# Eight fp32 identity matmuls written as transposes, and an unused tile 8 floats smaller

### What is the reference?

```python
def forgetting_attention(q, k, v, f_logit):
    seq = q.shape[1]
    log_f = jax.nn.log_sigmoid(f_logit.astype(jnp.float32))
    cum = jnp.cumsum(log_f, axis=1).transpose(0, 2, 1)
    scale = HEAD_DIM ** -0.5
    outs = []
    for i in range(seq // Q_BLOCK):
        q0, q1 = i * Q_BLOCK, (i + 1) * Q_BLOCK
        qb, kb, vb = q[:, q0:q1], k[:, :q1], v[:, :q1]
        s = jnp.einsum("bqhd,bkhd->bhqk", qb, kb, preferred_element_type=jnp.float32) * scale
        s = s + cum[:, :, q0:q1, None] - cum[:, :, None, :q1]
        ...
```

### What was edited?

The eight calls of plain fp32 matmul with cumx as the stationary and the identity as the moving operand become calls of transpose, with the same output, the same input and the same identity. The unused tile "level" becomes 40 floats per partition instead of 48, so every tile that is allocated behind it starts 32 bytes lower in each partition.

```diff
-        sb("level", [P, 48])
+        sb("level", [P, 40])
...
                 for j in range(H1 // 2):
                     for t in range(NT):
                         off = (j % 2) * SEQ + t * P
-                        ins = pe.matmul(bank[4 + j // 2][0:D1 + 1, off:off + P], cumx[:, t, j, :], ident[:], start=True, stop=True)
+                        ins = pe.transpose(bank[4 + j // 2][0:D1 + 1, off:off + P], cumx[:, t, j, :], ident[:])
                 ins.then_inc(did("m_cumT"), 1)
```

### What does the profiler show before the change?

One profiled execution on the slowest core, in us unless ns is written; L12 is line 12 of the kernel. 1 busy time (PEld: TensorE's weight loads), 2 busy tenths in 40 slices (PEclk: granted clock), 3 DMA queues, 4 the chain that ended last, 5 costly groups with the idle time before them and its releaser, 6 DMA issues.

```text
span 1230.6 us, 16182 instructions
## 1 busy us (share of the span) xinstructions
PE 1219.0 (99%) x6422; PEld 1045.6 (85%) x6422; DVE 787.6 (64%) x936; ACT 617.4 (50%) x786; POOL 74.3 (6%) x123
## 2 busy tenths in 40 slices
PE   8999999999999999999999999999999999999998
PEld 7888888998888888899999888888888888888887
DVE  4756536897756655687777665654678756655545
ACT  5544436665544443655623444444457765454433
POOL 1000002002000000400001000000013100000000
PEclk9999999999999999999999999999999999999999
DMA  8997755451688774554201488876275437887740
GB/s 272 318 281 240 244 188 167 168 177 58 189 260 241 247 257 136 187 165 156 103 1 43 130 272 266 242 239 206 102 255 193 166 91 242 255 251 232 237 137 35
DMA packets 172307, 235.33 MB, mean 191 GB/s; under 512 B 13800, under 2 KB 127560, under 8 KB 172232
## 3 DMA queue, kind: packets, MB, share of 16 engines
q1 hardware_dynamic: 172232, 234.30, 59.2%
HBM read 221.67 MB, written 12.58 MB: 190 GB/s over the span
## 4 chain that ended last, share of the span: by engine, by line
PE 94%; DVE 3%; ACT 1%; POOL 1%; DMA 0%; issue 0%; SPq 0%; DVEq 0%; ACTq 0%; POOLq 0%
PE bank L1605 28%; PE bank L1607 28%; PE bank L1606 28%; PE bank L1997 2%; PE bank L2008 1%; PE bank L1639 1%; DVE y L1183 1%; DVE wlo L1066 1%; PE bank L1970 1%; PE bank L1963 1%; PE bank L1924 1%; PE bank L2016 1%; DMA raw<-in_ffn_w_dram 0%; PE bank L2113 0%; PE bank L2135 0%; PE bank L2100 0%
## 5 line engine op out<-in xcount | busy, mean ns | idle before, releaser
L1066 DVE TENSOR_TENSOR wlo<-raw,whi 128x2048 fp32r<-128x2048 f32 (+1 forms) x190 | 416.1, 2194 | 242.2 <-ACT whi L431 242.1
L431 ACT ACTIVATE whi<-raw 128x2048 fp32r<-128x2048 f32 x190 | 363.0, 1915 | 222.8 <-PE bank L1607 214.0
L1605 PE MATMUL bank<-whi,xThi 128*128 128x512 f32 x1024 | 401.8, 392 | 2.3 <-DVE xTlo L1547 0.9
L1607 PE MATMUL bank<-whi,xTlo 128*128 128x512 f32 x1024 | 398.8, 389 | 0.0
L1606 PE MATMUL bank<-wlo,xThi 128*128 128x512 f32 x1024 | 398.5, 389 | 0.0
L1605 PEld LDWEIGHTS bank<-whi,xThi 128*128 128x128 f32 x1024 | 192.3, 188 | 43.0 <-DVE xTlo L1547 1.5
L1607 PEld LDWEIGHTS bank<-whi,xTlo 128*128 128x128 f32 x1024 | 192.2, 188 | 40.4
L1606 PEld LDWEIGHTS bank<-wlo,xThi 128*128 128x128 f32 x1024 | 192.4, 188 | 38.8
L1605 PE MATMUL bank<-whi,hThi 128*128 128x512 f32 x352 | 137.3, 390 | 0.0
L1607 PE MATMUL bank<-whi,hTlo 128*128 128x512 f32 x352 | 137.0, 389 | 0.0
L1606 PE MATMUL bank<-wlo,hThi 128*128 128x512 f32 x352 | 136.9, 389 | 0.0
(11 more groups left out here) (389 smaller groups left out, 1139.8 us busy)
## 6 DMA issues: line engine op xcount, KB each, us to landing
raw<-in_ffn_w_dram SPq DMA_DIRECT2D x176, 256.0 KB, 4.5
raw<-in_ffn_w_in_dram SPq DMA_DIRECT2D x176, 256.0 KB, 4.1
raw<-in_ffn_w_dram SPq DMA_DIRECT2D x22, 1024.0 KB, 5.3
raw<-in_ffn_w_out_dram SPq DMA_DIRECT2D x22, 1024.0 KB, 5.3
raw<-in_gdn_w_in_dram SPq DMA_DIRECT2D x16, 1024.0 KB, 5.3
hidden<-hblk SPq DMA_DIRECT2D x44, 256.0 KB, 5.2
hraw<-hidden SPq DMA_DIRECT2D x176, 64.0 KB, 3.3
raw<-in_w_in_dram SPq DMA_DIRECT2D x10, 1024.0 KB, 5.1
```

Of the source, the lines that this page charges most:

```text
L431: act.activation(whi[w % SPLIT][:], raw[w % RAW][:], ACT.Copy).then_inc(w_hi, 1)
L1066: dve.tensor_tensor(wlo[w % SPLIT][:, c], raw[w % RAW][:, c], whi[w % SPLIT][:, c].bitcast(F32), ALU.subtract).then_inc(w_lo, 1)
L1605: pe.matmul(psum, lhs[0], rhs[0], start=start, stop=False, skip_group_check=True)
L1607: return pe.matmul(psum, lhs[1], rhs[0], start=False, stop=stop, skip_group_check=True)
```

### How fast was the old version?

| | before |
|---|---|
| median of three runs | 1232.5 us (1232.37 to 1233.93) |
| the profiled execution's own time | 1232.37 us |
| its span in the trace | 1230.6 us |
| mean granted TensorE clock | 0.999 |
| PE / PEld busy | 1219.0 / 1045.6 us |
| DVE / ACT / POOL busy | 787.6 / 617.4 / 74.3 us |
| share of the chain that ended last: PE / DVE / ACT | 94% / 3% / 1% |

### Faster or slower?

The kernel now needs 0.61% more time.

| | before | after |
|---|---|---|
| median | 1233.85 us (6 runs, 1232.37 to 1234.1) | 1241.24 us (6 runs, 1239.9 to 1241.33) |
| ratio, 95% interval | | 1.0061, 1.0048 to 1.0075 |
| span of the profiled execution | 1230.6 us | 1239.5 us |
| mean granted clock of it | 0.999 | 0.998 |
| PE / PEld busy | 1219.0 / 1045.6 us | 1227.9 / 1046.2 us |

The changed kernel is 7.4 us slower. All engines but TensorE are busy for as long as before. On TensorE 8 records have gone and 8.9 us of busy time have come.

A forecast was written before the change was run, and what follows sets the result against it. The prediction took TensorE's matmuls to bound almost the whole kernel, but VectorE the stretch behind the changed line. Of 0.88 us saved only 0.2 reaches the end: 1232.5 - 0.2 = 1232.3 us, between 1230.0 and 1234.6.

The forecast's parts named there:

- The unused tile: "level" from 48 to 40 floats moves every tile behind it by 32 bytes per partition; given no cost, though not excluded.
- The transposes: Changed line, ahead of the value projection and first attention scores: eight passes fewer, 0.88 us of TensorE, 0.2 at the end.
- VectorE's wait of 0.20 us: Ahead of the maximum at 261.54 us, VectorE's only wait for TensorE from 241.7 us on; claimed as the whole gain.
- the other 0.7 us: After VectorE's last convolution tap at 283.37 us: TensorE, 0.88 us earlier, waits 0.7 us longer for VectorE.
- The way to a slower end: 1056 matmuls reading the hidden tiles: a 1.5% address cost would add 3.6 us, ending at 1235.9 us.
- the chance of 0.12: Whole kernel: chance given to an end slower by over 0.2%, beside 0.70 for within 0.2% and 0.18 for faster.

### Why was the prediction wrong on the unused tile, and right on the transposes?

The prediction had 1232.3 us and no measurable change. The kernel became 7.4 us slower, a ratio of 1.0061 (1.0048 to 1.0075), outside the range.

**The transposes: right.** The prediction said that a plain fp32 matmul against the identity leaves two records and a transpose one, so that TensorE loses eight passes, 0.88 us, and that only VectorE's wait of 0.20 us could pass on to the end. After the change there are eight records in place of sixteen and VectorE no longer waits. With the transposes alone the kernel took 1233.49 us beside 1233.75 (ratio 0.9995, 0.9986 to 1.0004), and in its trace the chain returned from VectorE to TensorE 0.17 us sooner. VectorE's convolution taps bound that stretch, and swallowed the other 0.7 us.

**The unused tile: the step that failed.** The prediction gave the shift no cost, since no instruction changes by it. With "level" at 40 floats and nothing else changed the kernel took 1239.93 us beside 1233.75 (ratio 1.0052, 1.0037 to 1.0067). This is the main cause, and all of the slowdown: in two profiled executions without a drop of TensorE's clock the spans were 1230.6 us before and 1238.2 us with the smaller tile. The shift moves the hidden tiles (hThi and hTlo, their high and low parts) by 32 bytes against the weight tiles. Matmuls of 512 columns that stream weights past a stationary block of the hidden tiles then follow one another at 233 to 234 ns instead of 227, each feed-forward output product takes 61.8 us instead of 60.1, and there are four: 6.8 of the 7.6 us. The other 144 such matmuls, in the second block's Q projection and its two embeddings (on xThi2, pThi and their low parts, which the shift moved too), give the rest to within what the traces resolve, 144 x 7 ns = 1.0 us. With 8 floats put ahead of the hidden tiles alone, in the changed kernel, the time was back: 1232.97 us, ratio 0.9999.

**The way to a slower end: right in kind, half in size.** The prediction named these very matmuls and priced a possible penalty at 1.5% of a step, 3.4 ns and 3.6 us. The measured step grew by 3%, 7 ns. The size had no row behind it; the chance of 0.12 leaned on the absence of a row that shows a layout cost, and in the kernel before all these products run at one step, 227 ns, so its trace had no such row to give.

**Not alignment, but distance.** With every tile 32 bytes lower, hThi stood at the same address as in the changed kernel, and its matmuls kept their 389 ns and 60.1 us per product. With only the weight tiles (raw as loaded, whi and wlo) 32 bytes lower, the hidden tiles and xThi, the stationary of the other products, stood at their old addresses, and all groups that stream 512 columns of weights went to records of 395-399 ns: 1257.25 us beside 1232.38, one execution each. So a matmul's rate depends on where its stationary tile lies relative to the weight tiles that stream through it. The matmuls of 256 columns, with the weights as the stationary, got faster in that kernel, 117 ns per step instead of 120: the distance counts for them too, and the old one isn't their best. A shift of 64 bytes cost less than one of 32: 0.6 us per product, 1235.68 us in all (ratio 1.0015, 1.0005 to 1.0025). No other engine has a part in it: in the changed kernel's output products the step is 232.7 ns on the mean where every other engine and the DMA were idle, beside 226.7 before.

The Trainium skill, in "SBUF — State Buffer", section "Who interferes with whom", gives TensorE two read ports, one for the moving operand and one for the weight load, and calls them independent. By that the distance between the two tiles would be of no account. For these matmuls it was: the same instructions on the same engine took 1.7 us more per output product once the two tiles' distance changed by 32 bytes, in either direction; the measurement decides.

**What stays open.** That the load of the next stationary block and the stream of the moving one get in each other's way in SBUF fits most of this, but is argued, not shown. The raw tiles moved together with whi and wlo where the weight tiles were lowered, so that run didn't part them; the moving operand is what a matmul reads of the three, and the step is as long while nothing writes or reads raw. Nor is it known which distances are good, beyond the three that ran: the original one is fast, 64 bytes off costs 0.6 us per product, 32 bytes off 1.7. In the kernel before, xThi and hThi both start a whole number of 512 bytes behind the first whi tile (81920 = 160 x 512 and 115712 = 226 x 512); whether that is what makes them fast wasn't tried. It can't be all there is to it: with a shift of 64 bytes the pass on hTlo kept its step (226 ns) while the two on hThi went to 229 and 232, and hTlo starts a whole 44 x 512 bytes behind hThi.

### What carries over to other kernels?

An unused tile, a changed tile size or a new small tile ahead of the large ones is a change to every matmul behind it: compare the step of one matmul between the stages of the trace, not the instructions. Where TensorE streams without a gap, 7 ns on a 227 ns step reaches the end whole, while 0.88 us taken off TensorE beside a busy VectorE brings 0.2. When a kernel grows by a fraction of a per cent for no reason, pad the moved tiles back to their old distance from the tiles that they are multiplied with, here 8 floats, and look at the step of one matmul from start to start.

### What did the runs show of the hardware that was not expected?

- The rate of a matmul of 512 columns in fp32r depends on the distance in SBUF between its moving and its stationary tile, and not on the stationary tile's own address: 227 ns per step at the original distance, 229 ns at 64 bytes off (18 steps from 149.85 to 153.97 us), 234 ns at 32 bytes off. With every tile 32 bytes lower it is 227 ns again.
- With the weights as the stationary and 256 columns moving, 32 bytes off made the step shorter, 117 ns instead of 120.
- TensorE's granted clock fell to its lower level, 1.2 GHz, for some 3 us in some executions, at a cost of about 1.4 us. In the changed kernel that was within 536 to 542 us (0.85, 0.50 and 0.79 in windows of 2 us, 1.00 on either side), where PE had been busy without a break since 510. The kernel with the transposes alone had its drop within 500 to 504 us (0.59 and 0.55), where PE had been busy for 3.62 of the 5 us ahead of it. The execution with the smaller tile alone showed none, though its PE was just as busy from 510 to 545 us, nor did the one before. It is why the spans of two profiled executions can differ by 1.4 us more, or less, than the medians.
